# Five gate tiles of the channel projection moved into the delta stage, as plain f32 products

**Profiler page.** The page is one execution under the profiler, slowest core; times in us unless marked ns, Lnnn a source line. Parts: engine busy times, 40 slices in busy tenths (PEclk is TensorE's granted clock), DMA queues, the critical chain, the costliest instruction groups (busy, mean ns, idle before and its releaser), DMA issues. The chain is left out here.

```text
span 882.5 us, 14178 instructions; the slowest of 8 cores (877.6 to 882.5 us)
## 1 busy us (share of the span) xinstructions
PE 786.4 (89%) x5546; PEld 697.6 (79%) x5546; DVE 510.4 (58%) x1026; ACT 355.3 (40%) x781; POOL 160.9 (18%) x163
## 2 busy tenths in 40 slices
PE   4999999999869999999999998929779959998597
PEld 3899988888658887888888887929779936777596
DVE  4554543333526777655555543796962658887681
ACT  5555532212323343333333334724233447774440
POOL 1000002822201121110000007400100033444330
PEclk9899999999979999999999999965976969999699
DMA  7543423333261344545355348301114979630351
GB/s 218 187 122 108 97 61 120 84 84 95 73 143 48 76 110 110 129 106 145 91 143 137 91 125 219 74 1 43 55 50 86 220 153 285 135 103 7 118 168 49
DMA packets 132706, 98.64 MB, mean 112 GB/s; under 512 B 14240, under 2 KB 120736, under 8 KB 132512
## 3 DMA queue, kind: packets, MB, share of 16 engines
q1 hardware_dynamic: 132640, 97.74, 42.2%
HBM read 70.98 MB, written 26.74 MB: 111 GB/s over the span
## 5 line engine op out<-in xcount | busy, mean ns | idle before, releaser
L58 PE MATMUL ap_ps<-ap_w_hi,h_hi 128*128 128x260 f32 (+1 forms) x400 | 133.6, 334 | 6.0 <-DVE ap_w_lo L425 4.5
L60 PE MATMUL ap_ps<-ap_w_hi,h_lo 128*128 128x260 f32 (+1 forms) x400 | 130.7, 327 | 0.0
L59 PE MATMUL ap_ps<-ap_w_lo,h_hi 128*128 128x260 f32 (+1 forms) x400 | 130.1, 325 | 0.0
L764 DVE SCALAR_TENSOR_TENSOR cp_acc<-cp_ps,taps,cp_acc 128x512 f32<-128x512 f32 (+2 forms) x96 | 72.0, 750 | 71.1 <-ACT cp_acc L700 68.9
L58 PE MATMUL cp_ps<-h_hi,cp_kv_hi 128*128 128x512 f32 x256 | 101.8, 397 | 6.1 <-DVE cp_kv_lo L753 6.1
L59 PE MATMUL cp_ps<-h_lo,cp_kv_hi 128*128 128x512 f32 x256 | 100.6, 393 | 0.0
L60 PE MATMUL cp_ps<-h_hi,cp_kv_lo 128*128 128x512 f32 x256 | 100.4, 392 | 0.0
L58 PEld LDWEIGHTS ap_ps<-ap_w_hi,h_hi 128*128 128x128 f32 x400 | 76.6, 191 | 12.8 <-DVE ap_w_lo L425 5.1
L60 PEld LDWEIGHTS ap_ps<-ap_w_hi,h_lo 128*128 128x128 f32 x400 | 76.4, 191 | 6.4
L59 PEld LDWEIGHTS ap_ps<-ap_w_lo,h_hi 128*128 128x128 f32 x400 | 76.7, 192 | 5.9
L58 PE MATMUL cp_ps_own<-h_hi,cp_own_hi 128*128 128x256 f32 (+1 forms) x224 | 65.5, 292 | 3.4 <-DVE cp_own_lo L753 3.4
(11 more groups left out here) (261 smaller groups left out, 1788.0 us busy)
## 6 DMA issues: line engine op xcount, KB each, us to landing
w_stage<-in_w_in SPq DMA_DIRECT2D x48, 512.0 KB, 4.9
ap_x_ring<-in_x SPq DMA_DIRECT2D x16, 512.0 KB, 4.1
k_s<-ap_x_ring SPq DMA_DIRECT2D x32, 256.0 KB, 2.8
a_s<-cp_out_t SPq DMA_DIRECT2D x32, 256.0 KB, 3.3
early_keys<-k_s SPq DMA_DIRECT2D x12, 512.0 KB, 22.4
v_s<-ap_v_out SPq DMA_DIRECT2D x16, 256.0 KB, 2.5
dl_K<-a_s SPq DMA_DIRECT2D x16, 256.0 KB, 5.7
dl_V<-a_s SPq DMA_DIRECT2D x16, 256.0 KB, 4.7
```

Of the source, the lines that this page charges most:

```text
L58: nc.tensor.matmul(out, w_hi, x_hi, start=first, stop=False)
L59: nc.tensor.matmul(out, w_hi, x_lo, start=False, stop=False)
L60: return nc.tensor.matmul(out, w_lo, x_hi, start=False, stop=last)
L764: nc.vector.scalar_tensor_tensor(part, bank(turn, back, start), taps[:, tap_tile(turn), TAPS - 1 - back:TAPS - back], part, ALU.mult, ALU. ...
```

**Timings so far.**

| | us |
|---|---|
| median of 3 runs | 883.27 (882.33 to 883.83) |
| profiled execution | 884.2, span 882.5 on its slowest core |
| spans of the eight cores | 877.6 to 882.5, mean granted clock 0.930 to 0.940 |
| TensorE busy | 786.4 (89%) |
| VectorE busy | 510.4 (58%) |
| ScalarE busy | 355.3 (40%) |
| GpSimd busy | 160.9 (18%) |
| moved by DMA | 98.64 MB, mean 112 GB/s |

**Computes.**

```python
h = rms_norm(x, norm_w)                       # x: (1, 2048, 1024) f32
proj = h @ w_in
(qkv_a, z_a, a_in, b_in, q_b, k_b, v_b, z_b,
 gate_a, gate_b) = jnp.split(proj, IN_SPLIT_IDX, axis=-1)   # gates: 1024 wide each
qkv_a = jax.nn.silu(causal_depthwise_conv(qkv_a, conv_w))
...
o_a = chunk_gated_delta_rule(q_a, k_a, v_a, g, beta)
...
o_b = diff_attention(q_b, k_b, v_b, lam)
...
y = jax.nn.sigmoid(gate_a) * y_a + jax.nn.sigmoid(gate_b) * y_b
x = x + y @ w_out
```

**Change tried.** Five gate tiles, the last five of `gate_b`, are no longer turns of the channel projection. At that stage's start SP stores the own 256 tokens of `h_hi` and `h_lo` to scratch `own_s` (1 MB each). In the delta stage both parts are loaded into the room of the second Y, behind the loads of K; VectorE adds them, behind products(1), to full f32 tokens. Five weight tiles (512 KB each) come through a ring of three: one tile of its own, and two in the room of the low part, free once the sum is done. TensorE multiplies them behind the four preparations and ahead of levels(0), eight plain f32 products a tile into four banks. ScalarE's Tanh, GpSimd's (x + 1) / 2 and SP's store work on one row tile. GpSimd's memset of the second Y moves behind the five tiles.

```diff
+LATE_GATES = 5
-    OWN_TILES = 3 * HEADS + GATE
+    OWN_TILES = 3 * HEADS + GATE - LATE_GATES
...
             sp.sem_clear(k.spent)
+            for part, tile in enumerate((h_hi, h_lo)):
+                sp.dma_start(k.own_s[part].rearrange("p (c t) -> p c t", t=OWN), tile[:, :, SEQ - OWN:SEQ].bitcast(F32)).then_inc(k.s_own_stored, 16)
...
+        late_w, late_row = sb("late_w", [P, KT, P]), sb("late_row", [P, OWN])
+        own_hi, own_lo = (Y[1][:, j * GK // 2:(j + 1) * GK // 2, :].rearrange("p k t -> p (k t)") for j in range(2))
+        late_ring = [late_w[:, :, :]] + [own_lo.rearrange("p (r c n) -> p r c n", r=2, n=P)[:, r] for r in range(2)]
+        late_bank = lambda f: psB[f % len(psB)][:, 0:OWN]
...
+            def load_late(f):
+                if f >= len(late_ring):
+                    sp.wait_ge(s_lm, f - len(late_ring) + 1)
+                elif f:
+                    sp.wait_ge(s_sum, 1)
+                col = COL_GB + D_MODEL - (LATE_GATES - f) * P
+                sp.dma_start(late_ring[f % len(late_ring)], ins["w_in"].rearrange("(c p) n -> p c n", p=P)[:, :, col:col + P]).then_inc(s_lw[f % len(late_ring)], 16)
+            def store_late(f):
+                sp.wait_ge(s_lrow, f + 1)
+                sp.dma_start(g_s[2 * D_MODEL // P - LATE_GATES + f], late_row[:, :]).then_inc(s_lst, 16)
+            sp.sem_clear(k.chan_spent)
             stored = k.s_stored
...
             load_k(3)
+            sp.wait_ge(k.s_own_stored, 2 * 16)
+            for part, tile in enumerate((own_hi, own_lo)):
+                sp.dma_start(tile, k.own_s[part]).then_inc(s_own, 16)
+            load_late(0)
             stored.wait(sp, stored.convs, stored.convs_end)
             load_v(0)
             load_v(1)
+            for f in range(1, len(late_ring)):
+                load_late(f)
+            for f in range(LATE_GATES):
+                if f + len(late_ring) < LATE_GATES:
+                    load_late(f + len(late_ring))
+                store_late(f)
...
-            nc.gpsimd.memset(Y[1][:, :, :], 0.0).then_inc(s_zero, 1)
...
             decay_own_keys()
+            for f in range(LATE_GATES):
+                pool.wait_ge(s_lt_, f + 1)
+                nc.gpsimd.tensor_scalar(late_row[:, :], late_row[:, :], 1.0, 0.5, ALU.add, ALU.mult).then_inc(s_lrow, 1)
+            pool.wait_ge(s_lm, LATE_GATES)
+            nc.gpsimd.memset(Y[1][:, :, :], 0.0).then_inc(s_zero, 1)
...
             gather(3)
+            for f in range(LATE_GATES):
+                act.wait_ge(s_lm, f + 1)
+                if f:
+                    act.wait_ge(s_lst, f * 16)
+                nc.scalar.activation(late_row[:, :], late_bank(f), ACT.Tanh, scale=0.5).then_inc(s_lt_, 1)
             levels(0)
...
             products(1)
+            dve.wait_ge(s_own, 2 * 16)
+            nc.vector.tensor_tensor(own_hi, own_hi, own_lo, ALU.add).then_inc(s_sum, 1)
             blocks_in(0)
...
+            def late_gate(f):
+                pe.wait_ge(s_lw[f % len(late_ring)], (f // len(late_ring) + 1) * 16)
+                if f >= len(psB):
+                    pe.wait_ge(s_lt_, f - len(psB) + 1)
+                for c in range(KT):
+                    last = nc.tensor.matmul(late_bank(f), late_ring[f % len(late_ring)][:, c, :], hidden[:, c, :], start=c == 0, stop=c == KT - 1)
+                last.then_inc(s_lm, 1)
             for n in range(PASSES):
                 prepare(n)
+            pe.wait_ge(s_sum, 1)
+            pe.wait_ge(s_lt, upto(LAST - 1))
+            for f in range(LATE_GATES):
+                late_gate(f)
             levels(0)
```

More of the change, by code:

```diff
@@ L623, in phase_chan_proj @@
         s_tanh, s_row, s_st, s_str = sem("tanh_ready"), sem("gate_ready"), k.s_stored.convs, k.s_stored.rows
+        k.chan_spent = range(s_m.num, s_row.num + 1)
         block = ctx.enter_context(nc.Block())
@@ L671, in _ @@
             k.s_stored.convs_end = [len(convs) // 2 * 16] * 2
-            k.s_stored.rows_end = [len(gate_rows) // ROWS * 16] * ROWS
+            k.s_stored.rows_end = [sum(r % ROWS == i for r in range(len(gate_rows))) * 16 for i in range(ROWS)]
         @block.gpsimd
@@ L871, in after, with phase_delta @@
         return passes * self.per_pass + self.names.index(name) + 1
-def phase_delta(nc, k, ins, a_s, qa_s, z_s, q_s, k_s, v_s):
+def phase_delta(nc, k, ins, a_s, qa_s, z_s, g_s, q_s, k_s, v_s):
     Q = NB // P
@@ L936, in phase_delta @@
         s_tk, s_kt, s_g, s_di, s_lt = sem("keys_transposed"), sem("keys_copied"), sem("products"), sem("decay_kept"), sem("products_decayed")
+        s_own, s_sum = sem("own_hidden_loaded"), sem("own_hidden_summed")
+        s_lw = [sem(f"late_weights{i}_loaded") for i in range(3)]
+        s_lm, s_lt_, s_lrow, s_lst = sem("late_projected"), sem("late_tanh"), sem("late_gate"), sem("late_stored")
         s_rows, s_in, s_sub, s_fwd, s_out = sem("rows_gathered"), sem("blocks_in"), sem("blocks_started"), sem("substituted"), sem("blocks_out")
@@ L945, in phase_delta @@
             "squared", "summed", "mean", "rstd", "normed", "out_transposed", "gated", "out_hi", "out_lo"))
+        own_hi, own_lo = (Y[1][:, j * GK // 2:(j + 1) * GK // 2, :].rearrange("p k t -> p (k t)") for j in range(2))
+        hidden = own_hi.rearrange("p (c t) -> p c t", t=OWN)
+        late_ring = [late_w[:, :, :]] + [own_lo.rearrange("p (r c n) -> p r c n", r=2, n=P)[:, r] for r in range(2)]
+        late_bank = lambda f: psB[f % len(psB)][:, 0:OWN]
         block = ctx.enter_context(nc.Block())
@@ L990, in _ @@
             load_v(3)
+            sp.wait_ge(s_lst, LATE_GATES * 16)
             sp.wait_ge(s_y6, PASSES)
@@ L1061, in level5 @@
                 g = group(n)
+                if n == PER:
+                    act.wait_ge(s_zero, 3)
                 act.wait_ge(s_y5, n + 1)
@@ L1271, in level5 @@
                 pe.wait_ge(s_t5c, n + 1)
+                if n == 0:
+                    pe.wait_ge(s_lt_, LATE_GATES)
                 if n % PER == 0:
@@ L1997, in build @@
     g_s = scratch("g_s", (2 * D_MODEL // P, P, OWN))
+    own_s = scratch("own_s", (2, P, KT * OWN))
     with ExitStack() as ctx:
@@ L2014, in build @@
         k.s_taps = ctx.enter_context(nc.semaphore("taps_loaded"))
+        k.own_s, k.s_own_stored = own_s, ctx.enter_context(nc.semaphore("own_hidden_stored"))
         k.s_chan = [ctx.enter_context(nc.semaphore(f"chan_w{i}_loaded")) for i in range(CHAN_RAW)]
@@ L2028, in build @@
         k.early_loads.tiles(nc, ctx, early_tiles)
-        phase_delta(nc, k, ins, a_s, qa_s, z_s, q_s, k_s, v_s)
+        phase_delta(nc, k, ins, a_s, qa_s, z_s, g_s, q_s, k_s, v_s)
         masks.close()
```

**Outcome.**

| | before | changed |
|---|---|---|
| median, us | 882.97 (4 runs, 882.33 to 883.83) | 878.52 (4 runs, 877.85 to 879.08) |
| profiled execution, us | 884.2, span 882.5 (core 2) | 879.08, span 877.2 (core 6) |
| spans of the cores, profiled | 877.6 to 882.5 | 866.4 to 877.2 |

The account below looks back on a forecast made before the run. TensorE bounds the projection; substitutions, group 0's levels, then states set the delta stage's end. Projection -14.4, first level copy +9.6 (sum's 3.1 within), clear +0.2 give -4.6 on the median 883.27: 878.7 us, range 872 to 885.

Parts of the forecast that it names:

- The projection, 14.4: Channel projection, bound by TensorE: five gate tiles at 2.88 us each come off one for one, 14.4 us.
- The clear, 0.2: Start of the delta stage: one semaphore clear ahead of the first key load adds 0.2 us, bounds 0 and 0.8.
- The sum, 3.1: VectorE between products(1) and the transposition: own tokens' load and sum delay it 3.1 us, bounds 0 and 7.
- The products in the hole, nothing: TensorE behind the preparations: tiles 0 to 3, 3.74 us each, fit its idle time and cost nothing.
- The rows, 6.5 beyond the 7.9: From gather(3)'s end to the first level copy on ScalarE: 14.4 us instead of 7.9.
- Both chains: Ahead of the first level copy: ScalarE's tanh-and-store rounds end at 601.1, TensorE's last late tile, awaiting weights, at 601.0.
- A round: Late rows: tanh, hop to GpSimd, scaling and store before the next tanh, 3.03 us, bounds 2.5 and 5.
- The levels, unchanged: Levels on TensorE and ScalarE behind the late tiles: left at their time.
- The whole: Total time: -14.4 + 9.6 + 0.2 = -4.6 us, put on the median: 878.7 us.
- Rival 1: Delta stage: late work nearly hidden, first level copy only 3.5 us later, 872.6 us; chance 0.15.
- Rival 2: ScalarE's late tanhs: the single row tile's store rounds decide, +19.5, 888.6 us; chance 0.20.
- Rival 3: Channel projection: VectorE or weights become its bound, half (7 us) is lost, total +2.6, 885.9 us; chance 0.10.

Follow-up runs that it names:

- e1: Changed kernel with the five gate tiles left out altogether, own tokens neither stored, loaded nor summed, semaphore clear kept: 0.9888 of the kernel before, 9.9 us less.
- e9: Kernel before with five own turns fewer in the channel projection, nothing else of the change: 0.9893 of the kernel before, 9.4 us less.
- e4: Changed kernel with four late tiles instead of five, one back in the projection: 0.9933 of the kernel before, 5.9 us less.
- e3: Changed kernel with all five tiles' products and weight loads but no late tanh or scaling, constant rows stored early: 0.9883 of the kernel before, 10.3 us less.
- e5: Changed kernel with five row tiles in place of one, so no tanh waits for a store: 0.9942 of the kernel before, 5.1 us less.
- e6: Changed kernel with the fourth and fifth weight loads ahead of the first row's store, one row tile: 0.9921 of the kernel before, 7.0 us less.
- e10: Changed kernel with five row tiles and the weight loads ahead of the stores, both edits together: 0.9889 of the kernel before, 9.8 us less.
- e12: Changed kernel with five row tiles, weights first, own tokens loaded before keys of passes 2 and 3, summed behind products(0): 0.9863 of the kernel before, 12.1 us less.

**Why the prediction came out.**

The time, its sign and the place of the price were right. Several sizes were not, and part of the agreement is luck. Step by step:

- **The projection, 14.4.** 14.25 in the traces with five tiles fewer. That all of it reaches the end is where the working was too simple: alone it is worth 9.4 to 9.9 us on the slowest core, 12.1 in the mean of the cores (e1, e9). In the changed kernel's profile the keys were in time (21.0), in e1 and e9 they were not.
- **The clear, 0.2.** The first load of keys is issued 1.51 us behind the last tanh before and 1.90 after, 0.39 more. That this is the clear is not shown: e9 has no clear and 1.84, e4 has it and 1.59.
- **The sum, 3.1.** In the mean 2.5 ahead of the transposition and 0.9 behind it, through GpSimd, together 3.4. The parts of the step were off against each other: on core 6 the load landed 1.7 us earlier than the place of V's loads said, the sum took 0.6 longer, and the overlap with GpSimd was not in the working.
- **The products in the hole, nothing.** Right (e3). From one tile's start to the next are 3.5 us, not 3.74. They start 1.8 us later than said, behind products(2), which the sum delays.
- **The rows, 6.5 beyond the 7.9.** 6.9 on the slowest core, 5.0 in the mean. Both chains are there, and of the like length that was said: on four cores the store ends last, on the other four the fifth tile, and e5 takes one away for nothing, e6 the other for 2 us, e10 both for 5. A round was put at 3.03 and measured 2.7 to 3.2 on most cores, and up to 4.5 where it met the weights. The scaling was 0.40 to 0.76, not 0.72 each time. The fifth tile ran 6.45 us on core 6, not 5.8: the clock came back 5.6 us after the work, not 4.2. By the Trainium skill (GPSIMD Engine Reference, "Engine selection") one-input work runs roughly at line rate on GpSimd, and the prediction's estimate from it was 0.3 us. Three of the five scalings, at 0.40 to 0.50, are nearer to it than to 0.72, and the two beside VectorE's copies (0.76 and 0.70) are not.
- **The levels, unchanged.** 20.4 before and 20.7 in the mean to the first states' residual: right here. In e6 they are 19.5.
- **The whole.** The +9.9 of the two slowest cores is made of -1.2 at the keys (core 2 before had them late, 22.8 for a mean of 21.3), 3.1 and 1.1 for the sum and what it does to the substitutions, and 6.9 for the rows. In the mean of the cores the price is 8.0, which is 1.8 under the 9.8 of the prediction, and the span falls by 7.1 (879.7 to 872.6). The slowest core gains only 5.3 in these two executions, since the cores of the changed kernel lie 10.8 us apart and those of the kernel before 4.9. The price was too high for the mean, and the slowest core gains less than the mean; the two nearly cancel. That 878.5 meets 878.7 this closely is luck.

**Rival 1**, nearly hidden, is what e10 to e12 make of it by other orders. **Rival 2**, the store rounds alone, is refuted as the sole price by e5, though on cores 0 to 3 they do end last. **Rival 3**, a projection that gives back less, was refused for its mechanism rightly (neither VectorE nor the weights became the bound), yet a part of its effect exists behind the stage.

**What to carry to other kernels.**

Work moved into an idle engine's hole costs what its companions cost: here forty f32 products were free and five rows of 128 KB were not, because a single row tile tied ScalarE, which is in order, to four round trips through memory ahead of work that the end waits for. Before taking away one such chain, look for a second of the same length beside it, here a load queued behind a store that it does not need: each alone gave 0 to 2 us, both 5. And price a shortened stage at the end of the program, not at its own: 14.25 us in the stage were 12 in the mean of the cores and 9.4 to 9.9 on the slowest.

**What was not expected of the hardware.**

- VectorE's scaling of 128x1024 took 4.25 us beside GpSimd's memset of 4,096 columns: it ended at 593.28, the memset at 592.74 (the lines shown in the result). It lay ahead of an 11 us wait and cost nothing. Before it took 0.69:

```profile
599.47 0.69 DVE L1141 TENSOR_SCALAR dl_T<-dl_A 128x1024 f32<-128x1024 f32 x1
```

- The clock's fall behind a stop came after 4.9 us in one place and 5.4 in another, and its rise behind the return of work after 4.2 and 5.6. The 4.2 was counted from 612.6, where the states begin; TensorE was busy in all of 600 to 612.6 at 0.50. A stop need not last so long to cost: on core 3 of the changed kernel TensorE stood for 2.25 us ahead of the fifth tile, and the clock fell 0.3 us into the tile, which took 5.41 us:

```profile
578.96 5.41 PE L1410 MATMUL dl_psB<-dl_Y 128*128 128x256 f32 x16 [2.25 <-DMA dl_Y<-in_w_in]
...
579.00:580.00 1.00, 1.00 (x3) 0.87 (x4) 1.00 (x2) 0.38 (x1) 0.36 (x1) 0.62 0.00 0
```

- A wait of 4.49 us for keys made the transpositions behind it 1.6 us longer (3.54 against 1.97), at a granted clock of 0.50 (e9).
